# Running the first half of a chunked recurrence beside the triangular solves instead of beside attention

### What is the reference?

```python
def rwkv7_time_mix(zr, zk, zv, zw, za, zg, ...):
    ...
    def step(state, inp):
        r_t, d_t, k_t, v_t, kk_t, a_t = inp
        sa = jnp.einsum('bhij,bhj->bhi', state, -kk_t)
        state = (state * d_t[:, :, None, :] + sa[..., None] * (kk_t * a_t)[:, :, None, :]
                 + v_t[..., None] * k_t[:, :, None, :])
        return state, jnp.einsum('bhij,bhj->bhi', state, r_t)
    _, y = lax.scan(step, jnp.zeros((B, H, N, N), f32), xs)
    ...
    y = ((y - mean) * lax.rsqrt(var + GN_EPS)).reshape(B, S, H * N)
    y = y * ln_g.astype(f32) + ln_b.astype(f32)
    ...
    return (y * g.astype(f32)).astype(zr.dtype)

def first_block(...):
    ...
    o_moba = moba_attention(qm, km, vm).reshape(B, S, MOBA_WIDTH)
    ...
    mixed = g_moba * (o_moba @ w_proj_moba[l]) + g_rwkv * (o_rwkv @ w_proj_rwkv[l])
```

### What does the change do?

Chunks 0 to 3 of the recurrence run in the steps of the second solve, with PSUM banks 4, 6 and 7; the solve keeps 0 to 3 and the projections keep 5. Chunks 4 to 7 run in the first eight of twelve steps beside attention, with banks 0, 4 and 7, attention with 1 to 3, projections with 5 and 6. The second solve has 8 projection pieces instead of 16; the stage beside attention has 24. The products with the zero state of chunk 0 are left out. The states lie in places that are free early; the variance and scaling of both halves of y come together after attention, the scaling beside the projection `pm`. The order of weight loads follows the new schedule.

```diff
+DOTS = ((0, 0, 0, 2, 0, 0, 0, 2, 0, 2, 0, 2), (0, 2, 0, 0, 0, 2) + (0, 2) * 3, (2, 2) + (0,) * 10)
+UNITS = ((2,) * 12, (0,) * 4 + (1,) * 8, (2,) * 12)
+STATES = ((0,) * 12, (1, 1, 1, 0, 1, 1, 0, 1, 1, 0, 1, 0), (1,) * 8 + (0,) * 4)
+HEADS = (3,) * 11 + (0,)
-DOTS = ((0, 0, 0, 2, 0, 0, 0, 2, 0, 2, 0, 2), (0, 2, 0, 0) * 2 + (0, 2) * 2, (0, 2, 0, 0) * 2 + (0, 2) + (0,) * 6)
-UNITS = ((2,) * 12, (1,) * 8 + (2,) * 4, (1, 0) * 5 + (1, 2, 2, 1, 1, 0))
-HEADS = (3,) * 11 + (0,) * 5
...
 def dma_order():
...
     def free(c):
-        return chunk_before(c) + (0.5 if CHUNKS[c][0] == "adr" else -1.5)
+        b = chunk_before(c)
+        return b + 0.5 if CHUNKS[b][0] == "adr" else split_at.get(CHUNKS[b], b)
...
-            banks = [bank(("ws", c, par)) for par in range(2)]
+            if c > 0:
+                banks = [bank(("ws", c, par), of) for par in range(2)]
...
-                p.wait_ge(*on(("out", ("ws", c, 1))))
+                p.wait_ge(*on(("out", ("ws", c, 1)) if c > 0 else ("out", ("u0", 1))))
...
-                    for x in range(4):
+                    for x in range(1 - hf, 4):
...
 # TensorE, front()
+        state_ring = {"ids": [4, 6, 7], "at": 0}
+        steps = states(state_ring)
         for hf in range(2):
+            if hf == 1:
+                ring["ids"], ring["at"] = [0, 1, 2, 3], 0
+                side["ids"], side["at"] = [5], 0
             for i, _ in enumerate(pair(hf)):
+                some(steps, STATES[hf][i])
                 some(fill, UNITS[hf][i])
                 some(dots, DOTS[hf][i])
...
+        ring["ids"], ring["at"] = [1, 2, 3], 0
+        side["ids"], side["at"] = [5, 6], 0
+        state_ring["ids"], state_ring["at"] = [0, 4, 7], 0
...
-        for i, _ in enumerate(states()):
+        for i in range(12):
+            some(steps, STATES[2][i])
             some(fill, UNITS[2][i])
             some(dots, DOTS[2][i])
             some(at, HEADS[i])
-            if i == 9:
+            if i == 1:
                 y_sum("y mean", 0, m.Yy, ("out", ("y", 1)))
-            if i == 11:
-                y_var(0)
-            if i == 13:
-                spread(("y inverse", 0), m.Yrt[0], ("y inverses", 0))
-        some(fill)
-        y_sum("y mean", 1, m.Yy, ("out", ("y", 3)))
+            if i == 8:
+                y_sum("y mean", 1, m.Yy, ("out", ("y", 3)))
+        ring["ids"], ring["at"] = [0, 1, 2, 3, 4, 7], 0
+        y_var(0)
+        y_var(1)
         finish(fill)
-        y_var(1)
         steps = proj_steps("pm", 8, "oms")
         some(steps, 4)
-        spread(("y inverse", 1), m.Yrt[1], ("y inverses", 1))
+        for hf in range(2):
+            spread(("y inverse", hf), m.Yrt[hf], ("y inverses", hf))
         finish(steps)
...
 # VectorE, front()
+        recur = states()
         for hf in range(2):
             for i, _ in enumerate(zip(group(2 * hf), group(2 * hf + 1))):
+                some(recur, STATES[hf][i])
                 some(fill, UNITS[hf][i])
                 some(dots, DOTS[hf][i])
...
 # VectorE, states()
-        v.wait_ge(*v.last())
-        q.memset(ST[:, 0, :, :], 0.0).then_inc(*v.up(("state", 0)))
...
-            for par in range(2):
+            for par in range(2 if c > 0 else 0):
...
-                v.wait_ge(*on(("out", ("u0", 3))))
+                v.wait_ge(*on(("out", ("u0", 2 * hf + 1))))
...
+                if c == 0:
+                    v.wait_ge(*on("q sums"))
+                    TT(ST[1], new, decay.broadcast_to([P, 4, 64]), ALU.mult, ("state", 1))
+                    v.mark(("out", ("state", 0)))
+                else:
+                    TT(ST[c + 1], new, ST[c], ALU.add, ("out", ("state", c)))
+                    TT(ST[c + 1], ST[c + 1], decay.broadcast_to([P, 4, 64]), ALU.mult, ("state", c + 1))
```

More of the change, by code:

```diff
@@ L58 @@
 PEER_BASE = FEW * PIECE
-ARENA = 36200
+ARENA = 36352
 BLOCKS = (0, 1, 3, 2)
@@ L172, in dma_order @@
     lo, hi = CHUNKS.index(("in_v", 0)), CHUNKS.index(("adr", 15)) + 1
+    split_at = {}
+    feed = Feed(lambda n, name, j: split_at.setdefault((name, j), feed.taken))
+    for _ in CHUNKS:
+        feed.take()
     def free(c):
-        return chunk_before(c) + (0.5 if CHUNKS[c][0] == "adr" else -1.5)
+        b = chunk_before(c)
+        return b + 0.5 if CHUNKS[b][0] == "adr" else split_at.get(CHUNKS[b], b)
     return list(range(lo)) + sorted(range(lo, hi), key=free) + list(range(hi, len(CHUNKS)))
@@ L320, in front @@
         A = Arena(ar, FEW * PIECE, ARENA)
-        self.cA, self.sA, self.tS = A.take(T), A.take(T), A.take(256).rearrange("p (q i) -> p q i", q=4)
+        self.cA, self.sA, st_first = A.take(T), A.take(T), A.take(256)
         self.cwide = ar[:, A.at:A.at + 1024]
@@ L345, in front @@
         st_at = R.at
-        self.ST = R.take(2048).rearrange("p (c k i) -> p c k i", c=8, k=4)
+        R.take(2048)
         L = Arena(ar, lora_at, lora_at + 1536)
@@ L353, in front @@
                        for _ in range(2)]
+        st_more = A.take(256)
         S = Arena(ar, places_at, A.at)
@@ L362, in front @@
         self.squares = [Q.tiles(4), Q.tiles(4)]
-        self.rot, self.k_root = self.squares
-        self.c_sigmoid = flat(self.rot)
+        self.rot, self.k_root = self.squares[0][:, 0:2, :], self.squares[1]
+        self.c_sigmoid = flat(self.squares[0])
+        k_root = flat(self.k_root)
+        spans = [self.c_sigmoid[:, 512:768], self.c_sigmoid[:, 768:1024], st_first, st_more] + [
+            k_root[:, 256 * c:256 * c + 256] for c in range(3)]
+        self.ST = [None] + [x.rearrange("p (k i) -> p k i", k=4) for x in spans]
         self.sqH, self.rsH = ar[:, places_at:places_at + 2048].rearrange("p (k t) -> p k t", k=8), self.Ysq[:, 0, :]
@@ L917, in pair, with states @@
         yield
-    def states():
+    def states(of):
         ST, U, WT = m.ST, m.U0, m.WT
@@ L935, in states @@
             if c < 7:
-                bs = bank(("state", c))
+                bs = bank(("state", c), of)
                 p.wait_ge(*on(("out", ("turned", "kd", 1))))
                 outer(bs, kdT, lambda par, k, f: vT[rb:rb + 32, hf, f], True)
-            banks = [bank(("ws", c, par)) for par in range(2)]
-            p.wait_ge(*on(("out", ("wt", 2 * hf + 1))))
-            p.wait_ge(*on(("state", c)))
-            for k in range(4):
-                for par in range(2):
[L944 to L947, removed]
+            if c > 0:
+                banks = [bank(("ws", c, par), of) for par in range(2)]
+                p.wait_ge(*on(("out", ("wt", 2 * hf + 1))))
+                p.wait_ge(*on(("state", c)))
+                for k in range(4):
+                    for par in range(2):
+                        lo = 64 * par
+                        ins = mm(banks[par][rb:rb + 32, k * 64:k * 64 + 64], [(WT[lo:lo + 64, k, cs], ST[c][lo:lo + 64, k, :])])
+                        if k == 3:
+                            ins.then_inc(*p.up(("ws", c, par)))
             yield
             if c < 7:
-                p.wait_ge(*on(("out", ("ws", c, 1))))
+                p.wait_ge(*on(("out", ("ws", c, 1)) if c > 0 else ("out", ("u0", 1))))
                 outer(bs, beT, lambda par, k, f: U[rb:rb + 32, hf, par, k, :], False).then_inc(*p.up(("state mm", c)))
@@ L954, in states @@
                 gs = (2 * hf, 2 * hf + 1)
-                banks = [bank(("y", g)) for g in gs]
+                banks = [bank(("y", g), of) for g in gs]
                 for g in gs:
@@ L968, in states @@
                             cx = 4 * hf + x
-                            ins = mm(o, [(ST[lo:lo + 64, cx, k, :], m.rd[lo:lo + 64, k, cx * 32:cx * 32 + 32])],
+                            ins = mm(o, [(ST[cx][lo:lo + 64, k, :], m.rd[lo:lo + 64, k, cx * 32:cx * 32 + 32])],
                                      start=False, stop=k == 3 and x == 3, skip=True)
@@ L1045, in front @@
         some(fill, 5)
+        state_ring = {"ids": [4, 6, 7], "at": 0}
+        steps = states(state_ring)
         for hf in range(2):
+            if hf == 1:
+                ring["ids"], ring["at"] = [0, 1, 2, 3], 0
+                side["ids"], side["at"] = [5], 0
             for i, _ in enumerate(pair(hf)):
+                some(steps, STATES[hf][i])
+                if hf == 1 and 5 <= i < 9:
+                    partners(2 * i - 10)
                 some(fill, UNITS[hf][i])
@@ L1052, in front @@
                     blksum("k norm", m.squares[1], ("qk squared", 1))
-                if hf == 1 and 5 <= i < 9:
-                    partners(2 * i - 10)
+        ring["ids"], ring["at"] = [1, 2, 3], 0
+        side["ids"], side["at"] = [5, 6], 0
+        state_ring["ids"], state_ring["at"] = [0, 4, 7], 0
         at = attention("moba", 8, 64, lambda h: [(head(m.qk[:, 0:4, :], h), head(m.qk[:, 4:8, :], h))],
@@ L1559, in front @@
         at = attention("moba", 8, evac, m.att1[1], m.att1[0], paired=True)
-        for i in range(16):
+        for i in range(12):
             some(fill, UNITS[2][i])
@@ L1563, in front @@
```

(39 more changed lines are left out.)

### Where does the old version spend its time?

The page is one execution under the profiler, slowest core; times in us unless marked ns, Lnnn a source line. Parts: engine busy times, 40 slices in busy tenths (PEclk is TensorE's granted clock), DMA queues, the critical chain, the costliest instruction groups (busy, mean ns, idle before and its releaser), DMA issues.

```text
span 1714.4 us, 27220 instructions
## 1 busy us (share of the span) xinstructions
PE 1638.3 (96%) x11462; PEld 1492.9 (87%) x11462; DVE 1134.8 (66%) x1969; ACT 816.7 (48%) x1183; POOL 123.8 (7%) x54
## 2 busy tenths in 40 slices
PE   6999988979999999999999999999999998999998
PEld 4889876979999999998899888888898787999996
DVE  5784865654699889996544676555675464556675
ACT  4745434334454444444444544444434755455663
POOL 0001232000648000000000000000000000000000
PEclk8999988989999999999999999999999998999999
DMA  9534323334455555455655686555754443445331
GB/s 396 210 126 167 111 99 128 129 138 151 170 172 197 175 182 173 161 184 180 215 207 175 214 290 221 190 191 194 272 194 154 145 152 134 166 158 171 127 130 63
DMA packets 48460, 300.56 MB, mean 175 GB/s; under 512 B 5585, under 2 KB 6097, under 8 KB 15826
## 3 DMA queue, kind: packets, MB, share of 16 engines
q1 hardware_dynamic: 43442, 290.28, 48.1%
q10 hardware_dynamic: 4896, 8.54, 1.3%
HBM read 288.18 MB, written 9.44 MB: 174 GB/s over the span
## 4 chain that ended last, share of the span: by engine, by line
PE 85%; DVE 8%; ACT 4%; DMA 2%; issue 1%; SPq 0%; DVEq 0%; ACTq 0%
PE ps L597 84%; DVE WL L1949 2%; DVE ar L1922 1%; ACT ar L1349 1%; DVE ar L1933 1%; DMA ar<-in_ada 1%; DVE ar L2249 1%; ACT WH L1357 1%; DMA vec<-in_vec 0%; DMA ar<-in_in_rkv 0%; PE ps L778 0%; ACT L1349 0%; DVE ar L1941 0%; DVE ar L2078 0%; DVE RL L1965 0%
## 5 line engine op out<-in xcount | busy, mean ns | idle before, releaser
L1949 DVE TENSOR_TENSOR WL<-ar,WH 128x1024 fp32r<-128x1024 f32 (+1 forms) x428 | 503.2, 1204 | 334.9 <-ACT WH L1357 334.1
L597 PE MATMUL ps<-RH,WH 128*128 128x256 f32 x2136 | 629.5, 295 | 21.0 <-DVE WL L1949 6.7
L597 PE MATMUL ps<-RL,WH 128*128 128x256 f32 x2136 | 611.7, 286 | 0.0
L597 PE MATMUL ps<-RH,WL 128*128 128x256 f32 x2136 | 611.2, 286 | 0.0
L1357 ACT ACTIVATE WH<-ar 128x1024 fp32r<-128x1024 f32 (+1 forms) x478 | 481.7, 1042 | 263.6 <-PE ps L597 248.2
L597 PEld LDWEIGHTS ps<-RH,WH 128*128 128x128 f32 x2136 | 417.1, 195 | 27.7 <-DVE WL L1949 8.1
L597 PEld LDWEIGHTS ps<-RL,WH 128*128 128x128 f32 x2136 | 417.7, 196 | 0.9 <-issue 0.2
L597 PEld LDWEIGHTS ps<-RH,WL 128*128 128x128 f32 x2136 | 417.1, 195 | 0.0
L597 PE MATMUL ps<-WH,RH 128*128 128x512 f32 (+1 forms) x832 | 323.8, 389 | 7.4 <-DVE RL L2443 4.3
L597 PE MATMUL ps<-WL,RH 128*128 128x512 f32 (+1 forms) x832 | 320.4, 385 | 0.0
L597 PE MATMUL ps<-WH,RL 128*128 128x512 f32 (+1 forms) x832 | 320.4, 385 | 0.0
(11 more groups left out here) (155 smaller groups left out, 941.6 us busy)
## 6 DMA issues: line engine op xcount, KB each, us to landing
ar<-in_u SPq DMA_DIRECT2D x64, 1024.0 KB, 4.9
ar<-in_v SPq DMA_DIRECT2D x64, 1024.0 KB, 4.9
ar<-in_adr SPq DMA_DIRECT2D x16, 1024.0 KB, 5.5
ar<-in_ada SPq DMA_DIRECT2D x8, 1024.0 KB, 12.5
ar<-in_in_g SPq DMA_DIRECT2D x8, 1024.0 KB, 4.9
ar<-in_wq SPq DMA_DIRECT2D x8, 1024.0 KB, 4.9
far_gates<-ar ACTq DMA_DIRECT2D x32, 256.0 KB, 2.0
ar<-far_gates SPq DMA_DIRECT2D x16, 512.0 KB, 3.8
```

What stands on the lines that cost most here:

```text
L597: ins = q.matmul(o, l, r, start=start and i == 0, stop=stop and i == len(pairs) - 1, skip_group_check=skip)
L1949: q.tensor_tensor(l[:, x:z, :], src[:, x:z, :], h[:, x:z, :].bitcast(F32), ALU.subtract).then_inc(*v.up(("lo", n, i)))
```

### How fast was the old version?

| | |
|---|---|
| time, median of 3 | 1721.06 us (1718.77 to 1721.08) |
| span of the profiled execution | 1714.4 us |
| busy share of the span: TensorE, VectorE, ScalarE, GpSimd | 96%, 66%, 48%, 7% |
| mean granted TensorE clock | 0.976 of full |

### What did the forecast say?

TensorE, busy 96% of the span, was taken to set the time almost everywhere except in the recurrence's serial chain. A gain of 13 us less 6 us lost in the second solve made 7 us: 1714 us, range 1703 to 1722.

### Did it help?

Change in run time: +0.72%.

The changed kernel takes 1733.3 us, median of 4 (1729.22 to 1734.15), against 1720.87 us for the kernel before, the median of 4 beside it: 1.0072 of the time before, 95% interval 1.0059 to 1.0085, so 12.4 us slower. The forecast was 1714 us. The profiled execution took 1734.15 us, with a span of 1732.3 us. The spans of the two profiles, 1714.4 and 1732.3 us, lie 17.9 us apart, more than the medians: the profile of the kernel before is of an execution faster than any timed one.

The account below looks back on a forecast made before the run.

Parts of the forecast that it names:

- The idle time beside attention will shrink, and the clock there rise: Beside attention: 8 of 12 us of idle go, 4 us from the clock, 1 us of removed work, 13 us gained.
- The 38 us of projection work laid beside attention cover its waits: Beside attention: projection units go from 12 or so to 24, at 3.4 us each, about 38 us more dense work.
- The second solve will lose 6 us: Second solve: no unit in four steps, four banks, one projection bank, state chain on VectorE; 6 us of idle and clock.
- the sum: Whole kernel: 13 us gained beside attention less 6 us lost in the second solve, 7 us faster.
- strongest way to the other side: Second solve: each step waits out its evacuation, 12 steps at 1.5 us plus lower clock, 1726 us; slower had 0.16.
- The scaling of the first half of y, put off, costs nothing while projections cover it: After attention: moving the scaling of the first half's y there costs nothing while projections cover it.
- The products with the zero state are worth 1 to 2 us: First chunk of the recurrence: leaving out 16 small matmuls with the zero state saves an estimated 1 to 2 us.
- The walk takes about 9 us a chunk: Serial chain of the recurrence: additions to U from 236.1 to 310.8 us, eight chunks long, about 9 us a chunk.

### Why was the prediction wrong?

The change makes the kernel 12.4 us slower (1.0072, interval 1.0059 to 1.0085). It trades lost time beside attention for lost time in the second solve, about one for one, and a late weight load comes on top. The second solve is here the stretch from the first transpose of the first half's solved inverse to that of the second half; the stretch beside attention goes from there to the second split of the mixed output. The solve: its stretch grew from 65.5 to 82.0 us, and the cut from six PSUM banks to four (and from two to one for the projections) is a cause that was shown alone: with it the kernel before took 1731.0 us, 9.8 us more, and 1723.25 us with only the rotary terms that were moved in the same edit, so the banks cost about 8 us. The load: with two loads moved ahead in their queue the changed kernel took 1726.4 us, 6.9 us less, which is more than half of the whole loss.

Take a stretch's length less its busy time on TensorE times its granted clock as the time lost there. Over both stretches, one profile each, 34.6 us were lost before, 46.7 us after the change, and 37.4 us once the two loads come earlier.

Point by point:

- *The idle time beside attention will shrink, and the clock there rise: 13 us gained with the removed work.* The size was right, behind another loss. From the second solve to the mix the time lost was 133.4 - 118.0 x 0.88 = 29.5 us before, 127.6 - 109.6 x 0.93 = 25.6 us after the change, and 120.3 - 108.9 x 0.96 = 15.8 us once the two loads come earlier: 13.7 us regained. With the loads in the order of the change only 4 us of it is left.
- *The 38 us of projection work laid beside attention cover its waits.* As the source of a gain this fails. Moved alone in the kernel before, eight pieces changed nothing (1722.28 us, 0.9999, interval 0.9988 to 1.0011): what they take along from the solve they leave open there. The size was misread too. The 286 ns of a matmul's record overlap the next record; in dense runs at full clock one starts every 0.12 us, so a piece holds TensorE for 1.4 us and not 3.4 us, and the 38 us are about 16 us. With the 16 pieces back in the solve and the loads in time, the time lost beside attention was still 119.2 - 104.6 x 0.93 = 21.9 us, 7.6 us less than before: that part comes without the pieces, from what else moved, the walk's first half above all.
- *The second solve will lose 6 us.* This is the step of the sum that failed. The same measure gives 65.5 - 62.3 x 0.97 = 5.1 us lost before and 82.0 - 69.2 x 0.88 = 21.1 us after: 16 us more, not 6. The forecast named the causes (no piece in four steps, four banks, VectorE's one queue) and priced them too low; priced at 1.5 us a step they stood in its strongest way to the other side, 1726 us. About 8 of the 16 us go with the banks: the kernel before lost 72.5 - 65.3 x 0.93 = 11.8 us in this stretch with the banks cut, and 64.5 - 60.9 x 1.00 = 3.6 us with the rotary terms alone. Another 6 are the room of the pieces that left. With all 16 put back and the loads in time the solve lost 83.0 - 73.8 x 0.92 = 15.1 us and was no shorter (83.0 us), so these 6 us are the other side of what the pieces cover beside attention, and no time of their own. By subtraction, the 2 us or so that remain go with the walk beside the solve and what it adds to the queue of VectorE; that was not isolated further. The walk's own matmuls are no loss but work that moved: with 16 pieces in both, the stretch holds 7.5 us more of it than before.
- *Waits on loads were not in the sum at all.* The change reorders the loads of one queue, and there a projection's weights waited behind loads for buffers that VectorE's dot products had still to empty. In the trace: out of the queue at 265.84 us, the matmul at 276.48 us, 8.1 us of TensorE idle, 7 us of the time.
- *The scaling of the first half of y, put off, costs nothing while projections cover it.* The time agrees: put back beside attention, it left the kernel at 1734.2 us. The cover does not: TensorE stood idle 6.5 us behind the scaling of both halves, and 7.7 us in pieces when the first was put back, with the late load there in both.
- *The products with the zero state are worth 1 to 2 us.* Not measured by itself. Across both stretches, busy time times clock fell by 1.4 us with the change and rose by 0.5 us with the loads in time; the clock's two digits do not resolve it.
- *The walk takes about 9 us a chunk.* From its first to its last addition to U (236.1 to 310.8 us) lie seven steps from chunk to chunk, not eight, so it is about 10.6 us a chunk. Nothing in the sum hangs on it.

With the loads in time and the 16 pieces back in the solve, the changed kernel takes 1723.8 us (1.0012 of the time before, interval 0.9997 to 1.0026): no difference that these runs resolve. So the exchange itself is even: 7.6 us less lost beside attention, 10.0 us more in the solve. That the walk beside the solve is worth its cost was seen against one other schedule only: on the changed kernel with the loads in time, all eight chunks beside attention (two a step at first) and the banks back with the solve gave 1732.9 us against 1726.4 us, 21 us more beside attention for 15 us less in the solve.

The Trainium skill, "SBUF — State Buffer", section "Who interferes with whom", says that a VectorE instruction with two SBUF inputs contends with a GpSimd instruction that reads SBUF, and that such contention on their shared ports is an exclusive lock. The trace of the change agrees, and it lengthened the longest wait of the solve. In that step the solve waits for a bank whose release stands behind two dot products in VectorE's queue (the operation at 221.76 us below). They took 2.17 and 3.35 us while GpSimd made low parts of weights (212.65 to 218.33 us), and 1.21 to 1.23 us each elsewhere. TensorE waited 5.8 us there, and 3.6 us in the same step of the kernel before with the banks cut, where the two took 1.22 us each.

```profile
213.95 2.17 DVE L2274 SCALAR_TENSOR_TENSOR ar<-ar 128x1024 f32<-128x1024 f32 x1
216.05 0.08 DVE L2274 DVE_READ_ACCUMULATOR ar<-ar 128x1 f32 x1
216.05 3.35 DVE L2274 SCALAR_TENSOR_TENSOR ar<-ar 128x1024 f32<-128x1024 f32 x1
219.34 0.08 DVE L2274 DVE_READ_ACCUMULATOR ar<-ar 128x1 f32 x1
219.44 1.75 DVE L1963 RECIPROCAL ar<-ar 128x256 f32<-128x256 f32 x1
221.23 0.42 DVE L1944 TENSOR_TENSOR X<-X,ar 128x256 f32<-128x256 f32 x1
221.76 0.69 DVE L1944 TENSOR_TENSOR ar<-ps,ar 128x512 f32<-128x512 f32 x1
```

### What carries over to other kernels?

Before two chains are laid side by side, count the PSUM banks that each step holds at once and find where the operation that frees the last one stands in its engine's queue: here a ring of four in place of six, and one bank in place of two for the filling, cost 8 us with no work added. Filling between the steps of a chain is nearly free as long as the chain sets the length, so taking it out saves little there: five pieces, 7 us of work, put back into this solve made it 1.2 us longer. Price filling by the distance from one start to the next (0.12 us here) and not by the length of a record (0.286 us), since the records of pipelined matmuls overlap. And when consumption is reordered, read the queue of loads again: a load behind one whose buffer is freed late is itself late, here by 8.1 us of idle TensorE.

### What was not expected of the hardware?

TensorE's granted clock fell with the gaps. In the second solve of the change it was 0.67, 0.67 and 0.66 in three windows of ten us, a mix of the levels 1.2 and 2.4 GHz, where TensorE had just stood idle behind VectorE or run small matmuls between waits; before, that solve ran at 0.97 on average. After the hole of 8.1 us the first projection matmuls lasted 0.41 us each and started 0.21 us apart, and 0.28 us each and 0.12 us apart after 284 us. A busy share hides this: from 180 to 200 us TensorE counts as 90% and 79% busy, at two thirds of its clock.
